# Branch A's slots in turn, its convolution by channel halves, and C's sums one half later in the two layers of a hybrid block

**Profiler page.** How to read it: one execution, slowest core, us unless ns; L and a number is a source line. 1 busy time by engine, 2 the same in 40 slices (tenths; PEclk the granted TensorE clock), 3 DMA queues, 4 the chain that set the end, 5 groups by cost and what they waited for, 6 DMA issues and landing times.

```text
span 1657.3 us, 16732 instructions
## 1 busy us (share of the span) xinstructions
PE 1581.3 (95%) x6534; PEld 1073.2 (65%) x6534; DVE 822.6 (50%) x1380; ACT 418.2 (25%) x813; POOL 117.1 (7%) x82
## 2 busy tenths in 40 slices
PE   7999999999989999999999999999997998999996
PEld 6895677778868888888886444555443444555542
DVE  8637434312146676778443257665314246765413
ACT  3652533430011011111000221242412132242321
POOL 4014000000000000000000130001001130001001
PEclk9999999999999999999999999999998999999998
DMA  5211111142222232222222211111121211111121
GB/s 207 64 39 51 52 51 43 52 139 75 65 64 77 77 102 77 82 97 77 93 85 77 64 51 51 51 51 52 46 76 43 64 51 51 39 52 39 39 77 51
DMA packets 31662, 111.56 MB, mean 67 GB/s; under 512 B 3520, under 2 KB 3776, under 8 KB 31072
## 3 DMA queue, kind: packets, MB, share of 16 engines
q1 hardware_dynamic: 31248, 108.26, 20.7%
q0 software_dynamic: 336, 2.23, 0.4%
HBM read 108.38 MB, written 2.10 MB: 67 GB/s over the span
## 4 chain that ended last, share of the span: by engine, by line
PE 88%; DVE 8%; ACT 3%; issue 1%; ACTq 1%; DMA 0%; POOL 0%; DVEq 0%; SPq 0%
PE PS L754 22%; PE PS L668 16%; PE PS L1100 7%; PE PS L716 6%; PE PS L508 6%; PE PS L408 5%; PE PS L627 3%; PE PS L640 3%; PE PS L484 2%; DVE SC L2134 2%; PE PS L847 2%; PE PS L804 1%; PE PS L610 1%; PE PS L820 1%; ACT PJ L1181 1%; PE PS L777 1%
## 5 line engine op out<-in xcount | busy, mean ns | idle before, releaser
L754 PE MATMUL PS<-HN,ring 128*128 128x512 f32 x896 | 412.7, 611 | 4.9 <-DVE HN L1733 4.9
L754 PEld LDWEIGHTS PS<-HN,ring 128*128 128x128 f32 x896 | 171.6, 196 | 207.3 <-issue 202.5
L668 PE MATMUL PS<-SC 128*128 128x257 f32 x528 | 121.9, 380 | 2.0 <-issue 2.0
L668 PEld LDWEIGHTS PS<-SC 128*128 128x128 f32 x528 | 100.1, 190 | 16.8 <-issue 2.4
L1100 PE MATMUL PS<-PJ,ring 128*128 128x512 f32 x256 | 110.2, 592 | 0.0
L508 PE MATMUL PS<-HN,ring 128*128 128x264 f32 x448 | 108.0, 396 | 2.2 <-ACT PJ L1243 2.2
L408 PE MATMUL PS<-HN,ring 128*128 128x264 f32 x448 | 102.7, 390 | 2.5 <-DVE HN L1733 2.5
L1356 ACT ACTIVATE SC<-PS 128x257 f32<-128x257 f32 x52 | 20.1, 386 | 326.9 <-PE PS L668 238.5
L508 PEld LDWEIGHTS PS<-HN,ring 128*128 128x128 f32 x448 | 84.8, 194 | 20.0 <-issue 3.7
L408 PEld LDWEIGHTS PS<-HN,ring 128*128 128x128 f32 x448 | 85.8, 192 | 17.8 <-issue 2.9
L1100 PEld LDWEIGHTS PS<-PJ,ring 128*128 128x128 f32 x256 | 48.6, 190 | 61.2 <-issue 61.2
(11 more groups left out here) (443 smaller groups left out, 2260.4 us busy)
## 6 DMA issues: line engine op xcount, KB each, us to landing
ring<-wst SPq DMA_DIRECT2D x188, 512.0 KB, 3.6
X<-xT SPq DMA_DIRECT2D x16, 264.0 KB, 5.5
V<-small POOLq DMA_DIRECT2D x2, 1024.0 KB, 6.2
outT<-X SPq DMA_DIRECT2D x8, 256.0 KB, 2.1
V<-s5w SPq DMA_DIRECT2D x1, 1280.0 KB, 10.6
consts<-cst SPq DMA_DIRECT2D x1, 1227.5 KB, 13.7
POS<-pos SPq DMA_DIRECT2D x1, 256.0 KB, 13.9
params<-par SPq DMA_DIRECT2D x1, 209.5 KB, 2.6
```

The costliest lines, as they stand in the source:

```text
L668: ins = mm(PS[bnk // 2][:, bnk % 2, 0:257], left[:, b * P:b * P + P], right[:, b, :], start=(b == 0), stop=(b == 3))
L754: ins = mm(bank(b), ring[:, r, i * P:i * P + P], HN[:, i, 0:SEQ], start=(i == 0), stop=(i == KD - 1))
```

**Old kernel.**

| | us |
|---|---|
| three executions | 1657.1, 1657.88, 1659.9 |
| median | 1657.88 |
| profiled execution, its own time | 1659.21 |
| its span | 1657.3 |
| PE busy in the span | 1581.3 (95%) |
| DVE busy | 822.6 (50%) |
| ACT busy | 418.2 (25%) |
| POOL busy | 117.1 (7%) |
| mean granted clock of PE | 0.978 |

**Computes.**

```python
for l in range(DEPTH_2):                                 # 2 layers
    h = rms_norm(x, pre_norm_g[l]); proj = h @ w_in[l]
    h = a_val * sigmoid(a_glu)                           # A: 31 taps per channel
    h = silu(layer_norm(causal_depthwise_conv(h, dw_w, dw_b)))
    y_a = (h @ pw_w + pw_b) * silu(a_gate)
    y_b = hgrn2_branch(...)                              # B: gated linear recurrence
    y_c = ssd_branch(...)                                # C: chunked state space
    y_d = mla_branch(...)                                # D: attention, 4 heads, rotary
    y = concatenate([y_a, y_b, y_c, y_d]) @ w_out[l]
    x = x + rms_norm(y, post_norm_g[l])
```

**Change tried.** The value and the gate of A come in turn: the slots are now value 0, gate 0, value 1, gate 1 (the host lays the weights out so), ACT applies Tanh to slots 5 and 7, and signals `a_act` behind slot 5 and again behind slot 7. On DVE `gated(cc)` multiplies one half, and `taps(cc, lo, hi)` runs one half's taps. The first half's 31 taps stand ahead of head 0; the other half's 31 are spread over heads 0 and 1. `b_prep` moves behind `weighed(0, 3)`. On PE `c_sums` moves behind `half(34)`. What is computed stays the same.

```diff
--- before.py
+++ after.py
@@ -1084,8 +1084,8 @@
                 half(32)
                 d_out()
                 half(33)
+                half(34)
                 c_sums()
-                half(34)
                 half(35)
 
                 take(2)
@@ -1465,7 +1465,8 @@
                 step(act.drain())
                 af(RD[:, :, :], RD[:, :, :], ACT.Exp, scale=-0.5).then_inc(SEMS["d_root"], 1)
                 evac(4, 6)
-                evac(5, 7)
+                evac(5, 8, ACT.Tanh)
+                mark("a_act")
                 act.wait_ge(*n("c_dve"))
                 step(af(R[0:4, 0:SEQ], R[0:4, 0:SEQ], ACT.Exp, scale=-1.0))
                 af(LB2[0:4, 0:1], v2(l, "alog", rows=4), ACT.Exp)
@@ -1475,7 +1476,7 @@
                 query(1)
                 act.wait_ge(*n("b_dve"))
                 af(LB[:, 4:6], LB[:, 4:6], ACT.Tanh, scale=0.5).then_inc(SEMS["b_act"], 1)
-                evac(6, 8, ACT.Tanh)
+                evac(6, 7)
                 query(2)
                 query(3)
                 evac(7, 9, ACT.Tanh)
@@ -2124,15 +2125,17 @@
                 link(ts(AC4, DT4, LB2[0:4, 0:1], None, ALU.mult))
                 v.tensor_tensor_scan(AC4, c("keep", 0, SEQ, 4), AC4, 0.0, ALU.mult, ALU.add).then_inc(SEMS["c_mul"], 1)
 
-                def taps(lo, hi):
+                def taps(cc, lo, hi):
                     for tap in range(lo, hi):
-                        for cc in range(2):
-                            x, w1 = HP[:, cc, tap:tap + SEQ], DWH[:, 32 * cc + tap:32 * cc + tap + 1]
-                            if tap == 0:
-                                ins = ts(CA[:, cc, :], x, w1, v2(l, "dwb", cc), ALU.mult, ALU.add)
-                            else:
-                                ins = stt(CA[:, cc, :], x, w1, CA[:, cc, :], ALU.mult, ALU.add)
-                        link(ins)
+                        x, w1 = HP[:, cc, tap:tap + SEQ], DWH[:, 32 * cc + tap:32 * cc + tap + 1]
+                        if tap == 0:
+                            link(ts(CA[:, cc, :], x, w1, v2(l, "dwb", cc), ALU.mult, ALU.add))
+                        else:
+                            link(stt(CA[:, cc, :], x, w1, CA[:, cc, :], ALU.mult, ALU.add))
+
+                def gated(cc):
+                    dve.wait_ge(*n("a_act"))
+                    link(stt(HP[:, cc, 30:542], PJ2[:, 8 + cc, :], 1.0, PJ2[:, 6 + cc, :], ALU.add, ALU.mult))
 
                 def scores(t):
 
@@ -2348,43 +2351,46 @@
                         released(stt(z, z, 0.5, bank(2 + cc), ALU.mult, ALU.mult), 2 + cc)
                     mark("y_done")
 
-                dve.wait_ge(*n("a_act"))
-                link(stt(HP[:, :, 30:542], PJ2[:, 8:10, :], 1.0, PJ2[:, 6:8, :], ALU.add, ALU.mult))
-                taps(0, 14)
+                gated(0)
+                taps(0, 0, 20)
+                gated(1)
+                taps(0, 20, TAPS)
                 scores(0)
                 scores(1)
 
                 scores(2)
-                taps(14, 16)
+                taps(1, 0, 3)
                 scores(3)
-                taps(16, 18)
+                taps(1, 3, 6)
                 weighed(0, 0)
-                taps(18, 20)
+                taps(1, 6, 9)
                 weighed(0, 1)
-                taps(20, 21)
+                taps(1, 9, 11)
                 scores(0)
-                b_prep()
+                taps(1, 11, 14)
                 weighed(0, 2)
                 scores(1)
+                taps(1, 14, 16)
                 weighed(0, 3)
+                b_prep()
 
                 if l == 0:
                     dve.wait_ge(SEMS["b_zero"], 1)
                 scores(2)
-                taps(21, 24)
+                taps(1, 16, 20)
                 b_pick(0)
                 b_next(0)
                 scores(3)
-                taps(24, 26)
+                taps(1, 20, 23)
                 weighed(1, 0)
                 b_diag()
                 weighed(1, 1)
-                taps(26, 28)
+                taps(1, 23, 27)
                 scores(0)
                 b_pick(1)
                 b_next(1)
                 weighed(1, 2)
-                taps(28, TAPS)
+                taps(1, 27, TAPS)
                 post("a_mul")
                 scores(1)
                 weighed(1, 3)
@@ -2507,7 +2513,9 @@
         misc[:, 64:96] = w2[:, c0 + 1412:c0 + 1444]
         misc[:, 96:128] = misc[:, 64:96][:, swap]
         slots += two(c0 + 1028) + [chunks(w2, slice(c0 + 1284, c0 + 1412)), chunks(misc, slice(0, P))]
-        for o in (0, 256, 3 * 256 + 256, 3 * 256, 3 * 256 + 512):
+        for o in (0, 256, P, 256 + P):
+            slots.append(chunks(w2, slice(o, o + P)))
+        for o in (3 * 256 + 256, 3 * 256, 3 * 256 + 512):
             slots += two(o)
         slots += [chunks(w2, s) for s in slices(c0, 6)]
         for o in (c0 + 772, c0 + 1444, 6 * 256, 512):
```

**Estimate beforehand.** PE, busy in 95% of the span, bounds the kernel; time can go only where it stands still or runs at half clock. 12.8 + 6.5 + 6.1 = 25.4 us off 1657.9 gave 1632.5, range 1629 to 1645.

**Outcome.** Change in run time: -1.6%.

The changed kernel took 1631.3 us (median of 4 runs, 1629.3 to 1634.0), the one before 1658.0 in the same rounds (1657.1 to 1659.9): ratio 0.9838, 95% interval 0.9821 to 0.9855. That is 26.7 less; the forecast was 1632.5. The profiled execution took 1631.1, its span 1629.3 at a mean granted clock of 0.988 (before 1657.3 at 0.978).

The account below looks back on a forecast made before the run.

Parts of the forecast that it names:

- C's sums: Moved behind `half(34)`: PE's 3.60 us wait at line 984 and the slow clock behind it go, 12.8 us in both layers.
- A's gate: Next to be late before line 1100 once `c_sums` moves; the seventh chunk was to have 1.4 us to spare.
- `b_prep`: Moved behind `weighed(0, 3)`: the 2.37 us wait in each layer and layer 0's 1.75 of slow clock go, together 6.5 us.
- A by halves: Third score tile in head 0 waits 0.9 us, not 2.32; with layer 1's 3.25 of slow clock, 6.1 us gained.
- The table load and the mark: On ACT ahead of C's logarithm: 1.28 us and some 0.2, making DVE's C decay and POOL's rotary work 1.5 later.
- The drain of 1.38: Skill's extra cost of ACT's table switch: start and scores 1.4 us later, the sum 22.6 and not 25.4.
- Exclusion for a whole instruction: Rival: DVE and POOL exclude each other throughout, 2.01 us a turn, scores at 995.1, time 1646.6 us; chance 0.15.
- The clock did not fall behind the first scores: Answers a rival: PE's clock falls there despite the shorter wait, gain 18.9 us, time 1639.0; chance 0.12.
- the slower case: Rival: linked taps on DVE hand turns to POOL more slowly; at 2.5 us per POOL operation, time 1677; chance 0.03.
- C's sums found no new wait: Answers a rival: A's gate takes 1.4 us longer, PE waits at the seventh chunk, time 1636.5; chance 0.05.
- signs of being wrong: Third score tile waiting over 2.3 us, low clock where PE did not stand still, or new waits at line 1100.

Follow-up runs that it names:

- four more: The changed kernel with one more rotary operation of 512 columns per head on POOL, four more in each layer (queries wrong): 1644.9 us, ratio 0.9917.
- the sums put back: The changed kernel with only `c_sums` put back ahead of `half(34)`: 1642.7 us, ratio 0.9916 to the kernel before.
- the split: The kernel with one tap later, with C's decay products split in two parts, one on each side of `half(24)`: 1627.6 us, ratio 0.9811.
- one tap later: The changed kernel with the last tap of the first half behind the third scores instead of ahead of the first: 1630.8 us, ratio 0.9841.

**Why the prediction was right.**

**C's sums, forecast 12.8: measured 12.5.** The wait fell to 0.17 (forecast 0.1), the 12 passes took 5.26 (5.2), and the clock stayed up. A's gate had its time: no wait behind 1191.00.

**`b_prep`, forecast 6.5: measured 6.5** in the changed kernel, twice 2.37 and the 1.75 of the slow half. `b_prep`'s query product ended at 1018.6 and PE came at 1019.50, a margin of 0.9 for 0.7. Made alone the edit gave 3.7 by the medians and 1.5 by the ratio, so this figure holds only beside the others.

**A by halves, forecast 6.1: measured 6.7.** 3.25 are layer 1's clock, of which the halves alone gained only 1.5, since it fell at the next wait; the idleness fell by 1.73 and 1.74, not 1.4. Against the mark at line 784 the scores came 42.6 later; the forecast, 991.3 - 948.28, is 43.0. Its parts: 0.785 for a linked tap was exact, a POOL operation cost 0.88 and not 0.92, with turns of 1.67 and not 1.70. The table load and the mark put the decay's start 1.6 later against the same mark (3.8 behind it for 2.2), forecast 1.5. ACT's rows:

```profile
947.94 1.28 ACT L1473 ACT_TABLE_LOAD   x1
949.23 0.72 ACT L1473 ACTIVATE R<-R,epsc 4x512 f32<-4x512 f32 x1
```

The activation starts 0.01 behind the load. The drain of 1.38 that the Trainium skill adds (ScalarE: Activation LUTs, What ACT_TABLE_LOAD costs) would have made the sum 22.6; it isn't there.

**The rivals.** Exclusion for a whole instruction (2.01 a turn) fell: 1.67 in the changed kernel and 0.885 an operation with four more, where it wanted 1.23. One tap goes by for one POOL operation, but the turn is 0.34 shorter than the two lengths together. By the Trainium skill (SBUF — State Buffer, Who interferes with whom) a DVE operation with two inputs in SBUF contends with a GpSimd operation that reads SBUF, and the port pair is locked exclusively; the trace agrees with the first and shows 1.67 where the lock would give 2.01. The clock did not fall behind the first scores (1.00 in layer 1, and 3.60 for the half in layer 0). Linked operations handed the turn over no more slowly than unlinked ones, so the slower case had nothing to stand on. C's sums found no new wait.

**One of its signs of being wrong came up:** a low clock where PE did not stand still, behind line 928. The prediction looked for slow stretches only behind idle ones. This one stood in the kernel before as well, in both layers, and so fell out of the difference:

```profile
1126.53 3.69 PE L928 MATMUL PS<-R,consts 4*128 4x512 f32 x8
1130.15 5.40 PE L754 MATMUL PS<-HN,ring 128*128 128x512 f32 x8
```

**What the sum did not have** is the size of the clock's own play. Idleness recovered is 6.9 (C) + 4.7 (B) + 3.5 (A) = 15.1; the other 10.7 of the four stretches is clock. The kernels of one part show how loosely such a clock term belongs to its edit. Alone, the three gained 15.6, 3.7 and 9.6 by the medians and 12.9, 1.5 and 6.8 by the ratios, where the terms were 12.8, 6.5 and 6.1. C's and A's terms lie within the intervals of the ratios; B's doesn't (at most 4.0), and A's came with other clock than forecast. That the forecast's clock terms came out together rests on all three waits going at once, and partly on luck: runs of the changed kernel itself lie 6 us apart.

**What to carry to other kernels.**

Where the bounding engine waits for a result, put one piece of filler of the length of the wait ahead of it; the gain is the idleness and, where the clock fell behind it, some clock on top (here 10.7 beside 15.1), but only the first is sure. If an engine's idle stretch is to be filled while another engine contends with it, take the price from a stretch where both run already. Compare clock terms over several executions, and take the idleness from the trace: a single run's slow stretches say little about an edit.

**What the runs showed that was not expected.**

- **Equal idleness costs the clock unequally.** Behind a wait of 3.60 before C's sums, the passes up to line 1100 took 11.57 and 11.45 in the kernel before, 11.63 and 11.64 with `b_prep` alone, 11.37 and 8.69 with the halves alone, and 8.69 and 10.39 with the sums put back, where 8.69 is full clock: 0 to 3.0 lost.
- **Clock losses without idleness come in one size.** Decay to sums took 65.5, 67.2 or 68.9 in kernels whose work there is the same: nothing, one or two stretches at half clock that lose 1.7 each. (C's half that was moved in is as long as the wait that it replaces.) In the changed kernel and in layer 0 of the split they began within 4 us behind four-row products of 512 columns. Whether the few rows matter was not tried.
- **The loss in sum.** PE's busy time times what is missing of the granted clock, added over windows of 0.5 us from layer 0's line 768 to the end of layer 1: 17.9 before, 8.0 in the changed kernel (twice), 10.0 with C's sums alone, 18.2 with `b_prep` alone, 13.2 with the halves alone, 9.8 with the sums put back, 14.2 with four more POOL operations, 6.3 with one tap later, 4.0 with the split.
- **DVE and POOL alternate strictly, in less than their lengths together:** a linked tap (0.785 alone) and a POOL operation (1.26 alone) take 1.67 a pair.
